# Attention sums over half key tiles, with the two heads' halves swapped between slots, and an earlier memory load

### Which function is being tuned?

```python
DIL_CONFIGS = ((128, 1), (512, 4), (2048, 16))   # (window, dilation) per head group
def _banded_attention(q, k, v, reach):
    # each query i attends keys j with |i-j| <= reach
    ...
    s = jnp.einsum('nbqd,nbkd->nbqk', qb, kw) * (hd ** -0.5)
    s = jnp.where(valid[None], s, NEG)
    p = jnp.exp(s - max)
    den = jnp.sum(p, axis=-1)
    out = jnp.einsum('nbqk,nbkd->nbqd', p, vw) / den[..., None]
```

### Which lines change?

Each key tile's sums are split into two halves of 64 keys. Because the reach is 64, a half tile touches 192 queries, not 256. In one slot the first head's lower halves and the second head's upper halves are issued alternately (mode `first`), in the next slot the other two combinations (mode `second`), for two steps together; key tiles that reach over from the block before (dilation 1) are still summed whole, in the middle of a slot's dense groups. Dilation 16 keeps whole tiles. The list `due` says at which slot each piece is issued. A block's sums now end at slot 2b+4 of its window, where they ended at 2b+3 for dilation 4. The load of `mem` is issued right after the scatter of the first keys, and two value groups move from the fill ahead of the first window into it.

```diff
+                for u in range(2):
+                    h0 = r * L + max(0, 128 * j + 64 * u - 64)
+                    h1 = r * L + min(L, 128 * j + 64 * u + 128)
+                    for bi, (b0, bw) in enumerate(blocks):
+                        x0, x1 = max(h0, b0), min(h1, b0 + bw)
+                        if x0 < x1:
+                            segs.append((bi, x0 - b0, x0 - q0, x1 - x0, u))
                 st.append((r * nb + j, q0, hi - lo, scol, segs))
...
-        while len(pend_pv) > keep:
-            pend_pv.pop(0)()
+    due = []
+    P.n["slot"] = 0
+    def at_slot(n, f, mid=False):
+        due.append([n, mid, len(due) + P.n["slot"] * 1000, f])
+    def sums_due(mid=False):
+        l = sorted((d for d in due if d[0] <= P.n["slot"] and (mid or not d[1])), key=lambda d: (d[0], d[2]))
+        for d in l:
+            due.remove(d)
+            d[3]()
...
-        def pv_part(si):
-            work = sorted(pv_steps[si])
-            for bi in sorted({v_[0] for v_ in work}):
-                its = [(a, b) for (v_, a, b) in work if v_ == bi]
-                allsegs = segs_of[bi]
-                mms = []
-                need_v = need_m = 0
-                n = P.count("pv")
...
+        def sums(bi, its, mode, start, last):
+            half = [[], []]
+            need_v = need_m = 0
+            n = P.count("pv") if mode != "first" else P.now("pv") + 1
+            for (s_, t_) in its:
+                kt, q0, nq, scol, segs = steps[s_][t_]
+                sj = ptile[s_]
+                parts = [v_ for v_ in segs if v_[0] == bi]
+                if mode == "whole":
+                    c0, c1 = min(v_[1] for v_ in parts), max(v_[1] + v_[3] for v_ in parts)
+                    parts = [(bi, c0, parts[0][2] + c0 - parts[0][1], c1 - c0, 0)]
+                for (_, bc, off, m_, u) in parts:
+                    half[u].append((u, sj["ip"], kt, bc, scol + off, m_))
+                need_v = max(need_v, P.v_ready[vslot, kt // 2])
+                need_m = max(need_m, sj["mask"])
+                if mode != "first":
                     P.v_free[vslot, kt // 2] = n
                     P.p_free[sj["ip"]] = n
...
+            if mode == "second":
+                half.reverse()
+            P.add("pv", mms=half, mode=mode, start=start, stop=last, jj=jj, vslot=vslot, need_v=need_v, need_m=need_m,
+                  nd=P.nd_free, half=P.count("pvh") if mode == "first" else P.now("pvh"), after=P.now("pvAB"))
+            if mode != "first":
+                P.n["pvAB"] = n
+            if last:
+                evict(bi, *blocks[bi], n, bi == len(blocks) - 1)
+        def schedule():
+            z = P.n["slot"]
+            for bi, lst in segs_of.items():
+                its = sorted(set(lst))
+                if dil == 16:
+                    at_slot(z + bi + 2, lambda bi=bi, its=its: sums(bi, its, "whole", True, True))
+                    continue
+                old = [v_ for v_ in its if v_[0] < 2 * bi]
+                its = [v_ for v_ in its if v_[0] >= 2 * bi]
+                if old:
+                    at_slot(z + 2 * bi + 2, lambda bi=bi, old=old, its=its: sums(bi, old, "whole", True, not its), True)
+                if its:
+                    at_slot(z + 2 * bi + 3, lambda bi=bi, old=old, its=its: sums(bi, its, "first", not old, False))
+                    at_slot(z + 2 * bi + 4, lambda bi=bi, its=its: sums(bi, its, "second", False, True))
+        schedule()
+        return s_part, len(steps)
...
-            drain_pv(1)
+            sums_due()
             mask = s_part(n)
-            pend_pv.append(lambda n=n: pv_part(n))
...
+            sums_due(True)
             while done < goal:
...
-        if n_pv > nslots:
-            pend_pv.append(lambda: pv_part(nslots))
+            P.n["slot"] += 1
...
-    fill = qk_groups(1, 0) + [v_group(1, kp) for kp in range(8)]
+    fill = qk_groups(1, 0) + [v_group(1, kp) for kp in range(6)]
     for n, f_ in enumerate(fill):
         if n == 2:
             P.add("rot", j=chain_k)
             P.add("scatter", j=chain_k)
+            P.add("memload")
         f_()
         if n == 1:
             P.allow(len(P.specs), after=15)
-        if n == 3:
-            P.add("memload")
         if n > 4:
             P.tick()
     P.add("xnorm", tt=16)
...
-            pass
+            vl = [v_group(1, 6 + kp) for kp in range(2)] if w == 0 else []
...
+                sums_due()
                 mask, pv = item()
-                pend_pv.append(pv)
+                at_slot(P.n["slot"] + 2, pv)
...
+                mode, v = a["mode"], vAs[a["vslot"]]
+                pe.wait_ge(s_pv, a["after"])
+                pe.wait_ge(s_pvh, a["half"] if mode != "first" else a["half"] - 1)
                 pe.wait_ge(s_aev, a["need_v"])
...
-                for (ip, kt, bc, pc, m_, first, last) in a["mms"]:
-                    for h in range(2):
-                        m = e.matmul(bank((NB, DB)[h])[:, bc:bc + m_], lhsT=v_cols(vAs[a["vslot"]], kt, a["jj"], h),
-                                     rhs=ps[ip][:, h, pc:pc + m_], start=first, stop=last, skip_group_check=True)
-                m.then_inc(s_pv, 1)
+                if mode == "whole":
+                    for n_, (u, ip, kt, bc, pc, m_) in enumerate(a["mms"][0]):
+                        for h in range(2):
+                            m = e.matmul(bank((NB, DB)[h])[:, bc:bc + m_], lhsT=v_cols(v, kt, a["jj"], h),
+                                         rhs=ps[ip][:, h, pc:pc + m_], start=a["start"] and n_ == 0, stop=a["stop"],
+                                         skip_group_check=True)
+                else:
+                    for n_, pair in enumerate(itertools.zip_longest(*a["mms"])):
+                        for h in range(2):
+                            if pair[h] is not None:
+                                u, ip, kt, bc, pc, m_ = pair[h]
+                                m = e.matmul(bank((NB, DB)[h])[:, bc:bc + m_],
+                                             lhsT=v_cols(v, kt, a["jj"], h)[64 * u:64 * u + 64, :],
+                                             rhs=ps[ip][64 * u:64 * u + 64, h, pc:pc + m_],
+                                             start=a["start"] and n_ == 0, stop=a["stop"], skip_group_check=True)
+                m.then_inc(s_pvh if mode == "first" else s_pv, 1)
...
```

More of the change, by code:

```diff
@@ L79, in band_steps @@
         for r0 in range(0, dil, 4):
-            steps.append([(r0 + i, (r0 + i) * 128, 128, 128 * i, [((r0 + i) // 4, 128 * i, 0, 128)]) for i in range(4)])
+            steps.append([(r0 + i, (r0 + i) * 128, 128, 128 * i, [((r0 + i) // 4, 128 * i, 0, 128, u) for u in range(2)])
+                          for i in range(4)])
         return steps, [(512 * b, 512) for b in range(4)], 1
@@ L335, in build @@
     s_bp = sem("b_ratio")
+    s_pvh = sem("pv_first_part")
     s_vset = sem("v_twos_set")
@@ L632, in a_final @@
         P.later(7, prods)
-    pend_pv = []
-    def drain_pv(keep):
-        while len(pend_pv) > keep:
-            pend_pv.pop(0)()
+    due = []
[7 more added lines that the diff above has]
+            d[3]()
     def step(**a_):
@@ L657, in att_items @@
                     segs_of.setdefault(sg[0], []).append((si, ti))
[L658 to L664, removed]
         ptile = {}
@@ L716, in run_window @@
+        schedule()
+        return s_part, len(steps)
     def run_window(w, dense):
-        s_part, pv_part, nslots, n_pv = att_items(w)
+        s_part, nslots = att_items(w)
         done = 0
         for n in range(nslots):
-            drain_pv(1)
+            sums_due()
             mask = s_part(n)
-            pend_pv.append(lambda n=n: pv_part(n))
             goal = (n + 1) * len(dense) // nslots
@@ L863, in pv @@
                 def pv():
-                    n = P.count("pv")
+                    n = P.n["pvAB"] = P.count("pv")
                     tiles = {t[0] for t in st}
@@ L936, in build @@
                     if n in (2, 3):
-                        drain_pv(3 - n)
+                        sums_due()
+                        P.n["slot"] += 1
                     if n == 13:
@@ L942, in build @@
                     if n == 13:
-                        assert not P.waiting
+                        assert not P.waiting and not due
                     P.add("merge", nh=nh, nc4=nc4, tb=tb, b=b, n=n, sg=sg_ready.get(n, 0), ml=P.weights("ML%d%d%d" % (nh, b, nc4 // 2)),
```

### Where does the old version spend its time?

How to read it: one execution, slowest core, us unless ns; L and a number is a source line. 1 busy time by engine, 2 the same in 40 slices (tenths; PEclk the granted TensorE clock), 3 DMA queues, 4 the chain that set the end, 5 groups by cost and what they waited for, 6 DMA issues and landing times.

```text
span 963.6 us, 16585 instructions; the slowest of 8 cores (950.9 to 963.6 us)
## 1 busy us (share of the span) xinstructions
PE 904.8 (94%) x5435; PEld 482.8 (50%) x5520; DVE 424.4 (44%) x656; ACT 466.2 (48%) x720; POOL 210.8 (22%) x206
## 2 busy tenths in 40 slices
PE   3897999999999999999999799998999999999996
PEld 2555446655666655645545344443444444444443
DVE  3632344656443564454343455553222222222476
ACT  5844774455675444566666466652222222222343
POOL 0100000000220000023223234436533343333200
PEclk9998999999999999999999899999999999999998
DMA  9975322424525155853427523144630070200395
GB/s 237 267 123 135 94 56 55 77 47 88 110 53 99 30 96 132 175 112 92 119 69 129 111 62 69 43 67 101 163 66 1 1 132 1 45 1 0 122 308 203
DMA packets 48210, 93.73 MB, mean 97 GB/s; under 512 B 9472, under 2 KB 26880, under 8 KB 47488
## 3 DMA queue, kind: packets, MB, share of 16 engines
q1 hardware_dynamic: 39456, 62.00, 23.0%
q0 software_dynamic: 8352, 30.41, 19.8%
q10 hardware_dynamic: 320, 0.26, 0.2%
HBM read 102.74 MB, written 10.72 MB: 118 GB/s over the span
## 4 chain that ended last, share of the span: by engine, by line
PE 78%; DMA 8%; DVE 4%; ACT 3%; issue 3%; SPq 3%; POOL 1%; DVEq 0%; ACTq 0%; POOLq 0%
PE psall L1031 29%; PE psall L1124 16%; PE psall L1135 8%; PE psall L1009 7%; PE psall L1149 6%; PE psall L1055 3%; PE psall L1044 2%; PE psall L1081 2%; DMA scr_f<-cB 2%; DMA arena<-arena 2%; DMA accn<-x 2%; PE psall L1066 2%; DMA arena<-scr_f 2%; DMA arena<-g_pre 1%; ACT za L1177 1%
## 5 line engine op out<-in xcount | busy, mean ns | idle before, releaser
L1031 PE MATMUL psall<-hT,ring 128*128 128x512 bf16 x1517 | 360.0, 383 | 6.9 <-issue 3.5
L1031 PEld LDWEIGHTS psall<-hT,ring 128*128 128x128 bf16 x1568 | 144.0, 98 | 179.1 <-issue 24.6
L1124 PE MATMUL psall<-hT,ring 128*128 128x512 bf16 x721 | 172.4, 379 | 0.8
L1248 ACT ACTIVATE pt<-psall 128x1024 bf16<-128x1024 f32 (+6 forms) x160 | 148.9, 931 | 20.7 <-PE psall L1044 10.7
L1278 ACT ACTIVATE arena<-psall,mb_sb 128x512 f32<-128x512 f32 x92 | 63.2, 687 | 177.1 <-PE psall L1124 177.1
L1423 DVE SCALAR_TENSOR_TENSOR arena<-arena,psall 128x512 f32<-128x512 f32 x96 | 66.0, 688 | 176.9 <-PE psall L1135 169.5
L1009 PE MATMUL psall<-ring,hT 128*128 128x256 bf16 x1024 | 122.8, 276 | 5.6 <-DVE hT L1337 5.6
L1215 ACT ACTIVATE arena<-psall 128x512 bf16<-128x512 f32 x128 | 76.2, 598 | 98.2 <-PE psall L1031 97.8
L1124 PEld LDWEIGHTS psall<-hT,ring 128*128 128x128 bf16 x736 | 72.0, 98 | 86.8
L1009 PEld LDWEIGHTS psall<-ring,hT 128*128 128x128 bf16 x1024 | 104.6, 114 | 19.8 <-issue 10.3
L1367 DVE TENSOR_TENSOR pt<-pt,mask_room 128x896 bf16<-128x896 bf16 (+1 forms) x80 | 55.0, 687 | 102.4 <-ACT pt L1248 102.4
(11 more groups left out here) (97 smaller groups left out, 813.3 us busy)
## 6 DMA issues: line engine op xcount, KB each, us to landing
ring<-w_in POOLq DMA_DIRECT2D x44, 512.0 KB, 7.3
out<-hT SPq DMA_DIRECT2D x16, 512.0 KB, 4.2
arena<-arena SPq DMA_DIRECT2D x94, 64.0 KB, 2.6
arena<-rpbg SPq DMA_DIRECT2D x16, 360.0 KB, 4.3
accn<-x SPq DMA_DIRECT2D x8, 512.0 KB, 13.1
accd<-x SPq DMA_DIRECT2D x8, 512.0 KB, 15.5
arena<-scr_f SPq DMA_DIRECT2D x32, 128.0 KB, 3.1
arena<-scr_f SPq DMA_DIRECT2D x16, 256.0 KB, 4.0
```

The source lines that it names most:

```text
L1031: m = e.matmul(o, lhsT=wv[:, c, col:col + 128], rhs=hT[:, c, j["tb"] * 512:(j["tb"] + 1) * 512], start=(c == 0), stop=(c == 7))
L1124: m = e.matmul(bank(b0), lhsT=wv[:, c, a["nc4"] % 2 * 128:a["nc4"] % 2 * 128 + 128], rhs=hT[:, c, sl], start=(c == 0), stop=(c == 7))
L1248: e.activation(out=ps[j["ip"]][:, :, lo:hi], in_=sv[:, :, lo:hi], func=AF.Exp, scale=sc_c if kind == "scoreC" else 0.125).then_inc(s_exp, 1)
```

### How fast was the old version?

| | |
|---|---|
| time, median of 3 runs | 963.81 us (963.46 to 964.27) |
| profiled execution, its own time | 964.65 us |
| its span, slowest core (core 4) | 963.6 us |
| spans of all cores | 950.9 to 963.6 us |
| TensorE busy | 904.8 us, 94% of the span |
| VectorE / ScalarE / GpSimd busy | 44% / 48% / 22% |
| sums of the dilated attention, L1055, x416 | 46.8 us busy |
| TensorE's waits for L1055 on VectorE's emptying, L1376 | 2.2 us in 7 waits |

### What did the forecast say?

The prediction took TensorE to bound the changed stretch: 8 us from sums plus 1.4 from the memory load, minus 6.5 given back in waits, made 2.9 us saved, so 961.0 us, range 956.5 to 965.5.

### Did it help?

Slower: a run takes 1.1% more time than it did.

The changed kernel takes 972.04 us (median of 5 runs) against 963.81 us: 1.0111 of the time before, 95% interval 1.0092 to 1.0129. The prediction was 961.0 us. In the profiled executions the slowest core's span went from 963.6 to 970.6 us, the median of the eight cores from 958.7 to 964.9.

What follows compares the result with a forecast made beforehand.

Steps and rivals of the forecast that it cites:

- the entry to the neighbourhood branch: Where the last window meets that branch: TensorE waits for two PSUM copies, gate ratios come a slot later; 3.5 us lost.
- the waits at the borders: Block sums end a slot later, where the next window's first sums stand; TensorE waits for two copies: 6.5 us given back.
- the two borders from dilation 1 to 16: Where dilation 1 meets 16, twice: TensorE waits at once for two copies out of PSUM, 1.5 us lost each.
- 8 us saved by the sums: Half-tile sums: 0.3 us saved in each of 16 blocks of dilation 1, 0.2 in each of 16 of dilation 4.
- the reach-over tile: In a block of dilation 1, the tile that reaches over from the block before needs 0.1 to 0.2 us.
- The memory load: At the start, ahead of the first exponential: the earlier load ends ScalarE's 1.27 us idle time; 1.4 us saved.
- The way to the other side that was named: Twice as many half-tile weight loads take back half the 8 us, border waits stand: 966 us; chance of slower 0.24.

### Why was the prediction wrong?

**The main cause.** The kernel became slower by 8.2 us because the end of each block of sums moved a slot later, into places where TensorE has to wait for that block's copies out of PSUM. At the entry to the neighbourhood branch that is one wait of 4.6 to 8.5 us, by core, and on the slowest core 5.4 us of work at a granted clock of 0.50 (1.2 GHz) behind it; the neighbourhood branch, the stage that follows the twelve attention windows, grew from 245.0 to 250.8 us (median of the eight cores, as all stage times here). With the last dilated window's sums put back to whole tiles in their old slots and the dilation-16 sums moved one slot on, the ratio to the kernel before fell from 1.0111 to 1.0035 and the branch took 243.5 us. Either repair alone showed in its own stage only and not in the whole time. In windows 1 to 9, the new slots with the old full-row matmuls cost 11.1 us (242.8 against 231.7), the half tiles gave 4.0 back (238.8).

**The named places were right, one size was not: the waits at the borders.** The prediction named the two borders from dilation 1 to 16 and the entry to the neighbourhood branch, at 1.5, 1.5 and 3.5 us. The first two were about right: TensorE's waits on copies there, most of them ScalarE's where VectorE's had been priced, came to 3.2 us together, and with the dilation-16 sums a slot later they were gone and windows 1 to 9 took 4.4 us less, 0.6 of which went on into window 10. The entry cost 5.8. It was priced as two copies (2.1 us) and ratios that come late. What the traces show is a queue: VectorE reached the copies only after a gate merge ahead of them (it multiplies a projection by its gate and writes over the buffer that GpSimd's products are read from), which on the slowest core waited 6.54 us for these products. Making only the products earlier, by whole tiles in window 10, brought TensorE's waits from 4.6 to 8.5 us down to 4.2 to 6.0 and left the branch at 251.5 us; ending window 11 a slot earlier, so that the copies go ahead of the gate merge, with the products still late (and the dilation-16 sums a slot on), brought it to 243.5 and the longest wait to 2.8 us. So the late products alone do not make the loss. That last run changed the slot and the order in the queue together. An estimate from the traces parts them: where the copies go first, the branch's sums begin 2.65 us after the start of the block's last matmul, and in the changed kernel 4.9 to 8.7 us after it; so what stands ahead of the copies is worth some 2.2 to 6.1 us by core, and the rest of each wait is the two copies themselves. No run shows that split. The Trainium skill, page "PSUM — Partial Sum Buffer", section "Engine vs sequencer instructions", says that the queues of ScalarE, VectorE and GpSimd are strictly first in, first out; the trace agrees: the copies, whose sums had started at 420.61 us, began at 427.46, right behind the merge of 426.86.

**The step that failed: 8 us saved by the sums.** Half tiles were to save 0.3 us in each block of dilation 1 and 0.2 in each of dilation 4. The matmuls themselves did what was said: a slot's sums went from 0.42 to 0.53 us with full rows to 0.29 with halves, and 4.0 us in windows 1 to 9 came from their shape alone. The Trainium skill, page "TensorE: Matmul & The Clock Gate", "Part 3: Packing small matmuls — row/col tiling", says that matmuls in different rows of the array run at once; the trace agrees, with 1344 columns in 0.29 us where a dense group needs 1.73 us for 4096. But the prediction priced the sums without the slots they stand in, and put the waits at the block ends inside the windows at nothing: in windows 1 and 4 to 7 those on copies out of PSUM rose from 1.4 to 5.0 us (mean of the eight cores), and waits on TensorE's own earlier sums, 2.0 us, were new. In dilation 1 the reach-over tile, put at 0.1 to 0.2 us, took 0.53: it fell at the end of a slot without a dense group behind it, and the next sums waited for its completion (0.26 us each time), by a semaphore wait that the change itself puts in. A block's two slots with it cost 1.11 us against 1.07 before. Where one window of dilation 1 follows another, twice, a border that the prediction did not name, the first sums waited 0.9 and 1.0 us for ScalarE's copies. In dilation 4 the sums fell from 0.96 to 0.62 us per block, and a wait of about 0.36 us on VectorE's copies took most of that back, since the block now ends in the shorter of two slots: the four windows of dilation 4 came to 118.8 us together, against 119.5. Windows 1 and 4 to 7, all with half tiles, came out together at 136.5 us, against 135.0. How much of the cost belongs to each of these waits was read from the traces and not isolated by a run.

**The memory load: under-sized.** It was put at 1.4 us. The early load took ScalarE's wait for `mem` away, and TensorE's wait for the first exponential is 3.9 us where it was 5.2 to 7.6 by core. With this part alone the stretch to the end of window 0 was 3.4 us shorter; that the time of the slowest core falls by as much was not shown (ratio 1.0003, 0.9968 to 1.0039).

**The sum.** Against 8 + 1.4 - 6.5 = 2.9 us saved stand, by stages: 5.5 us gained up to the end of window 0 (some 0.7 of it work that only moved into window 1), 7.1 lost in windows 1 to 9, 5.8 lost in the neighbourhood branch, 0.3 gained in windows 10 and 11: 7.1 us slower, beside 6.2 in the median span and 8.2 in the time of the slowest core. The way to the other side that was named, weight loads of the half tiles, was not it: the shape of the matmuls gained.

### What carries over to other kernels?

When a change moves the end of an accumulation, list what the next user of its PSUM bank does in that slot, and what stands in the copying engine's queue ahead of the copy; in this kernel one instruction that waited 6.54 us there held up the copies behind it. Price a sum in its place: a faster matmul gains nothing if it ends in a slot too short to hide its copies, and a small one wants a dense group behind it before anything waits for its completion. Where a change adds a wait of several us on TensorE, look in the trace for a half-speed stretch behind it: here the waits of 4.6 to 8.5 us at the entry had one on all eight cores.

### What did the runs show of the hardware?

A sum that waits for TensorE's own previous matmuls leaves 0.26 us idle, so that two matmuls of 128 columns, 0.28 us long, hold the next sums off for 0.53 us. The wait of 3.91 us at the start is still followed by a stretch at 1.2 GHz (the eight dense matmuls of 512 columns behind it took 3.60 us, as before the change, where 1.90 is usual), so shortening it from 6.9 us on that core saved the idle time but none of the slow stretch.
